# Scores two items ahead, convolution taps dealt out over the input product, and the weights' rests in four parts

## What was changed

Three things change. In the attention loop the scores of item n + 2 (before: n + 1) are made ahead, issued after the fill of the next head and before item n is turned, and VectorE takes their maximum at the end of item n; the fill goes three or two steps per item instead of two or one. In the input product the early steps of the branch are dealt out by `TAPS`, also within a gate and behind the norms, 61 of them instead of 67. In the whole kernel GpSimd takes each tile's rest in four instructions of two blocks each, and a block's matmuls wait for its own part.

```diff
@@ product, product_by_piece
-                t.wait_ge(self.w_ready, tile + 1)
+                t.wait_ge(self.w_ready, 4 * tile + at // (BLOCKS // 4) + 1)
@@ moving_product
-        t.wait_ge(self.w_ready, tile + 1)
+        t.wait_ge(self.w_ready, 4 * tile + 4)
@@ pool
-            g.tt(self.w_lo[n % 3][:, :, :], self.w_raw[n % 3][:, :, :], self.w_hi[n % 3][:, :, :].bitcast(F32),
-                 ALU.subtract, inc=self.w_ready)
+            for i in range(4):
+                b = slice(BLOCKS // 4 * i, BLOCKS // 4 * (i + 1))
+                g.tt(self.w_lo[n % 3][:, b, :], self.w_raw[n % 3][:, b, :], self.w_hi[n % 3][:, b, :].bitcast(F32),
+                     ALU.subtract, inc=self.w_ready)
@@ load
-                d.wait_ge(self.w_ready, n - 2)
+                d.wait_ge(self.w_ready, 4 * (n - 2))
@@ Mixer2
-    FILL = dict(conv=(12, 12, 8, 0), comp=7)
+    TAPS = dict(gate=[(0, 0), (1, 5), (1, 5), (1, 5)], a=(5, 5, 5, 0), row=(4, 5, 4, 5, 5), rot=2, kv=1, q=2)
...
+    def early_taps(self):
+        return sum(sum(x) if isinstance(x, tuple) else x for x in (*self.TAPS["gate"], self.TAPS["a"], self.TAPS["row"], self.TAPS["rot"],
+                                                                   self.TAPS["kv"], self.TAPS["q"]))
@@ pe (act alike: its steps of the branch come in one call, behind the last gate)
-            advance(branch, self.FILL["conv"][c])
...
+        advance(branch, self.early_taps())
         k.label("latents")
...
         self.pe_score(t, 0)
+        self.pe_score(t, 1)
         for n, (h, i) in enumerate(ITEMS2):
             if n % 9 == 0:
                 fill = self.pe_next_head(t, h + 1)
-            if n + 1 < len(ITEMS2):
-                self.pe_score(t, n + 1)
             if n and ITEMS2[n - 1][1] in self.GROUPS:
                 self.pe_weigh(t, n - 1)
-            advance(fill, 2 if h % 2 or n % 9 == 0 else 1)
+            advance(fill, 3 if h % 2 else 2)
             k.label(("fill", n))
+            if n + 2 < len(ITEMS2):
+                self.pe_score(t, n + 2)
             self.pe_turn(t, n)
@@ dve_gate
         v.tt(thirds_of(self.sig), k.view(p), thirds_of(self.rms), ALU.mult, inc=p)
+        advance(branch, self.TAPS["gate"][c][0])
         v.wait_ge(self.gate_sig, c + 1)
         v.tt(self.sig, self.sig, self.rms, ALU.mult)
+        advance(branch, self.TAPS["gate"][c][1])
@@ dve
         for c in range(2):
-            self.dve_gate(v, c)
-            advance(branch, self.FILL["conv"][c])
+            self.dve_gate(v, c, branch)
+            advance(branch, self.TAPS["a"][c])
         for n, i in enumerate((3, 4)):
             self.dve_row(v, i, n)
-            advance(branch, self.FILL["comp"])
+            advance(branch, self.TAPS["row"][i])
         self.dve_rotate_keys(v)
+        advance(branch, self.TAPS["rot"])
         self.dve_normed(v, ("kv rms",), (3, 4), 2, "kv_norm_g_2")
+        advance(branch, self.TAPS["kv"])
...
         self.dve_max(v, 0)
+        self.dve_max(v, 1)
         for n, (h, i) in enumerate(ITEMS2):
-            if n + 1 < len(ITEMS2):
-                self.dve_max(v, n + 1)
             self.dve_inverse(v, n)
...
             self.dve_products(v, ("fill", n))
             advance(branch, self.taps(n))
+            if n + 2 < len(ITEMS2):
+                self.dve_max(v, n + 2)
```

More of the change, by code:

```diff
@@ L1615, in act @@
             self.act_gate(a, c)
-            advance(branch, self.FILL["conv"][c])
         self.act_squares(a, (3, 4))
-        advance(branch, 2 * self.FILL["comp"])
         k.cast(a, k.products["rot",].tiles)
@@ L1621, in act @@
         self.act_squares(a, (0, 1, 2))
-        advance(branch, 3 * self.FILL["comp"])
         a.wait_ge(self.part, 2)
@@ L1675, in dve_root, with dve_gate @@
         self.k.root_newton(v, thirds_of(out), thirds_of(scratch), self.k.view(p), n, EPS, sums_taken=p)
-    def dve_gate(self, v, c):
+    def dve_gate(self, v, c, branch):
         k = self.k
@@ L1789, in dve @@
         for c in range(2):
-            self.dve_gate(v, c)
-            advance(branch, self.FILL["conv"][c])
+            self.dve_gate(v, c, branch)
+            advance(branch, self.TAPS["a"][c])
         for n, i in enumerate((3, 4)):
             self.dve_row(v, i, n)
-            advance(branch, self.FILL["comp"])
+            advance(branch, self.TAPS["row"][i])
         self.dve_rotate_keys(v)
+        advance(branch, self.TAPS["rot"])
         self.dve_normed(v, ("kv rms",), (3, 4), 2, "kv_norm_g_2")
+        advance(branch, self.TAPS["kv"])
         for n, i in enumerate((0, 1, 2)):
             self.dve_row(v, i, n)
-            advance(branch, self.FILL["comp"])
+            advance(branch, self.TAPS["row"][i])
         self.dve_normed(v, ("q rms",), (0, 1, 2), 3, "q_norm_g_2")
+        advance(branch, self.TAPS["q"])
         for c in (2, 3):
-            self.dve_gate(v, c)
-            advance(branch, self.FILL["conv"][c])
+            self.dve_gate(v, c, branch)
+            advance(branch, self.TAPS["a"][c])
         for n, i in enumerate((3, 4, 0, 1, 2)):
```

## The program it belongs to

```python
n = rms_norm(h, mix_norm_g)
z = n @ w_in
a, gate, c_q, c_kv, k_r = jnp.split(z, [512, 1024, 1408, 1664], axis=-1)
u = a * jax.nn.sigmoid(gate)
u = causal_depthwise_conv(u, conv_w, conv_b)          # 31 taps, 512 channels
u = jax.nn.silu(layer_norm_2(u, conv_ln_g, conv_ln_b))
q = rms_norm(c_q, q_norm_g) @ w_uq                    # 8 heads of 64 + 32
kv = rms_norm(c_kv, kv_norm_g) @ w_ukv
...
s = jnp.einsum('bqhd,bkhd->bhqk', qi, k) * scale      # per block of 128 queries
p = jax.nn.softmax(jnp.where(visible, s, NEG), axis=-1)
o = jnp.einsum('bhqk,bkhd->bqhd', p, v)
mix = concatenate([rms_norm(u, conv_out_g), rms_norm(o, attn_out_g)])
h = h + mix @ w_out
```

## Where the time went without the edit

| | |
|---|---|
| median of 3 runs | 4060.24 us (4058.21 to 4060.54) |
| the profiled execution's own time | 4059.24 us |
| its span | 4057.2 us |
| PE busy | 3594.9 us, 89% |
| DVE busy | 1872.4 us, 46% |
| ACT busy | 1132.4 us, 28% |
| POOL busy | 694.7 us, 17%, in 287 instructions |
| POOL, one tile's rest | 283 of 128x1024, 2455 ns each |
| mean granted TensorE clock | 0.929 |

### Its profile

The page is one execution under the profiler, slowest core; times in us unless marked ns, Lnnn a source line. Parts: engine busy times, 40 slices in busy tenths (PEclk is TensorE's granted clock), DMA queues, the critical chain, the costliest instruction groups (busy, mean ns, idle before and its releaser), DMA issues.

```text
span 4057.2 us, 38900 instructions
## 1 busy us (share of the span) xinstructions
PE 3594.9 (89%) x16574; PEld 2904.9 (72%) x16574; DVE 1872.4 (46%) x1809; ACT 1132.4 (28%) x1477; POOL 694.7 (17%) x287
## 2 busy tenths in 40 slices
PE   8888697999999777888788999999969899999797
PEld 6555375888888477655568899989857777777576
DVE  4444545222222668655436556446563323444323
ACT  3333233111111432333533111111132423322232
POOL 2111032222222211100001122212111111111042
PEclk9888798999999888888889999999989999999699
DMA  3000031111111210000011111111121111000132
GB/s 111 21 21 21 16 109 57 47 48 50 48 47 47 69 53 32 26 6 0 6 58 40 45 46 44 47 47 47 42 78 42 47 63 47 27 32 27 43 127 100
DMA packets 55892, 191.14 MB, mean 47 GB/s; under 512 B 6804, under 2 KB 7188, under 8 KB 55208
## 3 DMA queue, kind: packets, MB, share of 16 engines
q1 hardware_dynamic: 55720, 188.66, 13.6%
HBM read 171.78 MB, written 16.86 MB: 46 GB/s over the span
## 4 chain that ended last, share of the span: by engine, by line
PE 73%; DVE 17%; ACT 7%; issue 2%; DMA 1%; SPq 0%; DVEq 0%; ACTq 0%
PE psum L263 20%; PE psum L265 19%; PE psum L264 19%; PE psum L136 13%; DVE mix L105 3%; DVE res L96 2%; DVE work L96 2%; DVE res L105 2%; ACT work L124 1%; ACT w_hi L129 1%; DVE x_lo L96 1%; DVE x_lo L105 1%; DVE softmax_columns L111 1%; PE psum L134 1%; ACT L124 1%
## 5 line engine op out<-in xcount | busy, mean ns | idle before, releaser
L263 PE MATMUL psum<-x_hi,w_hi 128*128 128x512 f32 (+2 forms) x3472 | 1316.9, 379 | 100.1 <-DVE x_lo L96 32.9
L264 PE MATMUL psum<-x_lo,w_hi 128*128 128x512 f32 (+2 forms) x3472 | 1265.4, 364 | 0.0
L96 POOL TENSOR_TENSOR w_lo<-w_raw,w_hi 128x1024 fp32r<-128x1024 f32 x283 | 694.5, 2455 | 3327.1 <-ACT w_hi L129 3327.0
L265 PE MATMUL psum<-x_hi,w_lo 128*128 128x512 f32 (+2 forms) x3472 | 1262.4, 364 | 0.0
L263 PEld LDWEIGHTS psum<-x_hi,w_hi 128*128 128x128 f32 x3472 | 664.7, 191 | 222.8 <-issue 55.1
L129 ACT CAST w_hi<-w_raw 128x1024 fp32r<-128x1024 f32 x283 | 296.5, 1048 | 1660.1 <-PE psum L265 1653.3
L264 PEld LDWEIGHTS psum<-x_lo,w_hi 128*128 128x128 f32 x3472 | 665.7, 192 | 98.2 <-issue 20.3
L265 PEld LDWEIGHTS psum<-x_hi,w_lo 128*128 128x128 f32 x3472 | 662.4, 191 | 85.8
L263 PE MATMUL psum<-h_hi,w_hi 128*128 128x512 f32 x864 | 347.5, 402 | 36.7 <-DVE res L96 11.2
L265 PE MATMUL psum<-h_hi,w_lo 128*128 128x512 f32 x864 | 344.7, 399 | 0.0
L264 PE MATMUL psum<-h_lo,w_hi 128*128 128x512 f32 x864 | 342.7, 397 | 0.0
(11 more groups left out here) (243 smaller groups left out, 3589.8 us busy)
## 6 DMA issues: line engine op xcount, KB each, us to landing
w_raw<-w_dram SPq DMA_DIRECT2D x283, 512.0 KB, 3.2
res<-spill SPq DMA_DIRECT2D x4, 1044.0 KB, 8.8
res<-x_dram SPq DMA_DIRECT2D x8, 512.0 KB, 8.8
res<-x_dram SPq DMA_DIRECT2D x4, 1024.0 KB, 8.0
spill<-res SPq DMA_DIRECT2D x1, 4096.0 KB, 12.1
spill_a<-mix SPq DMA_DIRECT2D x8, 512.0 KB, 2.6
res<-spill_a SPq DMA_DIRECT2D x4, 1024.0 KB, 8.1
x_plain<-spill SPq DMA_DIRECT2D x4, 1024.0 KB, 8.6
```

Of the source, the lines that this page charges most:

```text
L96: self.mark(self.e.tensor_tensor(out, a, b, op), inc)
L263: t.e.matmul(out, whi, xhi, start=k == 0, stop=False, skip_group_check=True)
L264: t.e.matmul(out, whi, xlo, start=False, stop=False, skip_group_check=True)
L265: ins = t.e.matmul(out, wlo, xhi, start=False, stop=last_k, skip_group_check=True)
```

## On the chip

New time over old: 0.9971, so close to no change.

The changed kernel takes 4050.74 us (median of 7 runs, 4042.27 to 4051.16); the kernel before took 4060.54 us in 7 runs that go with them (4057.59 to 4064.48). The ratio is 0.9971, with a 95% interval of 0.9962 to 0.9981: 10 us faster, far less than forecast. The profiled execution of the changed kernel took 4046.16 us, 4.6 us less than its median.

The account below looks back on a forecast made before the run. The prediction took TensorE to bound both reordered stretches, the input product and the attention, so only its idle time could be removed. Its sum was 4060 - 20 - 30 - 10 + 5, about 4005 us, range 3965 to 4040 us.

Parts of the forecast that it names:

- 20 us in the input product: Input product: at most 5 or 6 taps between two results should remove TensorE's stalls of 12.7 and 10.2 us; about 20 us.
- 40 us in the attention: Attention: 30 us of TensorE's 72 us idle time back, and some 10 us more from a higher granted clock.
- 5 us back for a crowded fill: Attention: filling the next head's queries in fewer items lets pieces meet one bank; that 10.5 us wait may double; +5.
- zero for GpSimd's four parts: Whole kernel: a block's third matmul can start earlier, but GpSimd, busy 17% of the span, hardly holds anyone; zero.
- With the scores two items ahead, the maximum is ready before ScalarE asks: Attention: ScalarE's waits of 71.1 and 49.1 us for maxima delay copies TensorE needs; 30 of 72 us idle back.
- some 10 us more because denser work should raise the granted clock: Attention: denser TensorE work should raise the granted clock of 0.83, for some 10 us more.
- The rival that was held strongest: Attention: three-step fill stalls TensorE some 8 us in each of seven heads, maxima's wait already hidden; near 4075 us; slower: 0.04.

## Afterwards

### Why the prediction was wrong

The forecast was 4005 us (3965 to 4040), from 20 us in the input product, 40 us in the attention, 5 us back for a crowded fill, and zero for GpSimd's four parts. It came to 4050.74 us. Faster was right; the time lies outside the range. Putting parts of the change back or in one at a time gives this sum, in medians against 4061.0 us:

| step | measured | forecast |
|---|---|---|
| four parts for GpSimd | -35.6 (to 4025.48) | 0 |
| taps dealt out, on top | -7.3 (to 4018.17) | -20 |
| scores two items ahead, old fill, on top | -5.0 (to 4013.22) | -40 |
| fill in three or two steps, on top | +37.5 (to 4050.74) | +5 |

Against the forecast the scores fell 35 us short, the fill cost 32.5 us too much, the taps fell 12.7 us short, and the parts gave 35.6 us that no term had. The order matters to two of the rows: with the new fill in place, the scores two items ahead cost 8.1 us (4042.61 us without them).

**The main cause of the outcome is the fill.** The fill makes the next head's keys and queries in pieces between the items. One line, the number of its steps per item, costs 37.5 us and so takes back most of the 47.9 us that the other three gained: with that line alone put back, the kernel takes 4013.22 us. The prediction had said that the wait for the pieces' one bank, "now 10.5 us, may double", and its sum took 5 us for that. That wait did grow, from 13.2 us before to 24.7 us for both of its releasers, but most of the price lay elsewhere, in the granted clock, which the step did not price. Over the attention the clock fell from 0.86 to 0.79, in the first items of two heads from 0.95 to 0.71 and from 0.90 to 0.83, and the same matmuls took 363.3 instead of 333.7 us. Of 37.8 us between the attentions of the two traces, 29.6 are this clock and 8.3 idle time; 23.6 of the 29.6 are in the matmuls that weigh the values. That the line costs this, and that it is mostly clock, is shown. Why the clock falls stays open: in the large items, which lost their pieces, TensorE was not idle for longer (8.9 and 4.6 us in two windows, 8.8 and 5.3 with the line put back), the waits ahead of the weighings grew only from 53.6 to 59.3 us, and no run changed the clock by itself.

**"With the scores two items ahead, the maximum is ready before ScalarE asks", worth 30 us of TensorE's idle time, failed as a step.** Over the whole attention, with the old fill in both, ScalarE's waits for maxima fell from 134.6 us (scores one item ahead) to 63.4 us (two ahead), and that kernel gained 5.0 us. The step took ScalarE's waiting for TensorE's: TensorE stood 90.0 us in the attention with the scores one ahead, and 95.4 us with them two ahead, so the idle term came out as 5 us lost. The scores had stood between a turning (the transposing of the probabilities, which ScalarE copies out) and the weighing that waits for that copy, and they went behind it; the waits ahead of the weighings rose from 44.9 to 53.6 us. Moving the scores back between the two, still two items ahead and with the new fill, was worse than the changed kernel: that kernel took 4063.04 us, the weighing waited only 2.6 us, but the scores 65.9 us, nearly all of it for the bank that item n holds until its exponential is made. The term "some 10 us more because denser work should raise the granted clock" is another matter. With the old fill the clock rose from 0.82 to 0.86 and the busy time fell by 13.2 us, about the size forecast, but not by denser work, as TensorE was idle for longer. In the changed kernel, with the new fill, the clock fell instead (0.83 to 0.78).

**The input product was mis-sized.** The 12.7 us stall fell to 2.2, but the one of 10.2 us stayed to the tenth, because it isn't of this kind. From VectorE's timeline before, the instruction that frees the bank, and the first tap:

```profile
1458.79 1.25 DVE L96 TENSOR_TENSOR work<-psum,work 128x1044 f32<-128x1044 f32 x1
...
1475.87 2.84 DVE L102 TENSOR_SCALAR mix<-u_padded,vectors 128x1044 f32<-128x1044 f32 x1
```

The stall ends at 1460.1 us, 15 us ahead of the first tap: it waits for the first root of the norm, and no tap stands in front of it. The prediction had put it down to taps. Dealing the taps out made the input product 17.8 us shorter on top of the four parts (152.2 instead of 170.0 us between the same two matmuls). Yet the attention behind them took 436.8 instead of 426.1 us in the traces, and 7.3 us were left in the medians; as the two traces as a whole are only 2.3 us apart, some 5 of the 10.7 us can be a difference between executions. That six steps of the branch come later isn't the reason: a kernel that makes them up within the first twelve items took 4012.15 against 4013.22 us. The cause of this give-back is open.

**"GpSimd's four parts: I put this at zero" missed the largest gain.** The argument was that GpSimd hardly holds anyone. TensorE indeed waits for it only 1.6 us in the whole trace before. It is VectorE that it held, with no semaphore: an instruction that meets GpSimd's stands until that one ends, 2.93 us, where the same operation and size on another tile takes 0.69 us. This holds for the instructions shown with their operands in SBUF; sums of 128x512 with an operand in PSUM took 0.69 us whether they met GpSimd's or not. The kernel before with the four parts alone takes 4025.48 us. The hint was in the trace before: VectorE's instructions of one operation and size have two durations, `L102` 2924 ns on `up_conv` and 694 ns on another tile of 128x1024. With the parts alone VectorE's busy time fell by 128 us, and GpSimd's rose by 368 us and cost nothing that shows. Only where VectorE is on TensorE's path does that help: TensorE's waits for VectorE fell by 24.1 us (307.9 to 283.8), and the time by 35.6.

The rival that was held strongest, three steps an item stalling TensorE by 8 us in each of seven heads, was right to distrust the fill, but not in how: it put the price in the wait for VectorE's rotation, which with its other releaser grew by 11.5 us in all. Read as 4060 - 20 + 7 x 8, its terms give 4096 us and not the 4075 it names.

### What to carry to other kernels

Before fill work is moved, price more than its own wait: here moving it by one line cost 37.5 us, and in the traces the matmuls at a lower granted clock took 29.6 us more where idle time grew by 8.3. Check a wait of a helper engine against the idle time of the engine that bounds: 71 us less of ScalarE's waiting (134.6 to 63.4) were worth 5 us. And look for instructions of one operation and size that take two durations: two engines may then exclude each other without a semaphore, and a long instruction of the idle engine is worth cutting up, even if that engine becomes slower in all.

### What the runs showed of the hardware

- A VectorE instruction on SBUF tiles can stand for a whole GpSimd instruction that it meets: 128x1024 subtraction on GpSimd 2.40 us, a VectorE `TENSOR_SCALAR` of the same size that starts 10 ns later 2.93 us, behind a part of 128x256 1.27 us. One with an operand in PSUM did not: `res<-res,psum` of 128x512 took 0.69 us with and without.
- An instruction of GpSimd costs little to cut: 2400 ns in one, 4 x 739 ns (medians) in four, and 5.23 us where VectorE takes turns with it.
- Busy time times granted clock came to 282 to 287 us in the attention of seven kernels with the same matmuls, at clocks of 0.79 to 0.86, and to 295 us in the one whose scores waited most (373.75 us at 0.79). So a reordering can change TensorE's busy time by 30 us with no change of its work.
